# A decoder step on one core: plain float32 products in place of three split ones, a ring of four weight slots, loops written out

## The chip, the cores and the metric
The kernel runs on one core of a Trainium2 chip, as one program. TensorE multiplies and writes PSUM, VectorE and ScalarE do elementwise work, GpSimd is a fourth compute engine, and SyncE (SP) issues most of the DMA transfers. The metric is device time in microseconds. Two runs of the kernel before took 3767.76 and 3770.43 us, median 3769.1.

## The reference
It is one inference step of a decoder of two layers with width 1024, for a prompt of 1024 tokens and 8 sample sequences of one token each, so 1032 columns that share all weights. Everything is float32.

```python
for l in range(DEPTH):                      # DEPTH = 2
    h = rmsnorm(x, g_mix[l])
    if l % 2 == 0:                          # retention (4 heads) and stick-breaking attention (4 heads)
        y = concat(silu(rg) * head_layernorm(retention(q, k, v)), sb_attend(qs, ks, vs)) @ w_out
    else:                                   # Conformer: gate, 31-tap depthwise convolution, layernorm
        a, gt = split(h @ w1 + b1);  u = a * sigmoid(gt)
        y = silu(layernorm(dwconv31(u) + dwb)) @ w2 + b2
    x = x + y
    x = x + softmax((rmsnorm(x, g_cross[l]) @ wq) @ mk.T / 16) @ mv @ wo   # 4 heads, 256 memory rows
    u = rmsnorm(x, g_ffn[l]) @ w_up         # 1024 -> 2 * 2816
    gt, val = split(dwconv3(u) + dwb)
    x = x + (silu(gt) * val) @ w_down       # 2816 -> 1024
y = rmsnorm(x, g_final)
```
The samples attend over caches of their own (8 pages of 128 keys each for stick-breaking, 256 memory rows for cross-attention). Keys, values and all recurrent states are outputs too.

## The kernel before, in words
Activations are kept with features on the 128 partitions: `X` is 128 x 8 x 1032, eight chunks of 128 features, 1032 columns. A weight tile is 128 x 1024: all eight input chunks for one block of 128 output features. There are 224 tiles, in the order in which they are used: 12 for stick-breaking, 16 for retention, 8 for the output product, 8 and 8 for the query and output products of a cross-attention, 66 for a ConvFFN (44 up, 22 down), 16 and 8 for the convolution module, and then the 16 and 66 of the second layer. A product of a tile is 8 chunks (`chunk`) of 3 groups of 344 columns; the three groups fill the three PSUM banks of a set, and there are two sets, taken in turn. So a tile has 24 groups, and the 224 tiles 5376.

**Split products.** A float32 operand is held as two parts of type fp32r, the rounded value and the remainder: `Hh` and `Hl` for activations, `Wh` and `Wl` for weights, `Gh` and `Gl` for the ConvFFN's inner values. `three` (L398) issues three matmuls for every group: Wh with Hh, Wh with Hl, Wl with Hh. Other products of the kernel (scores, attention values, memory keys and values at L658 and L669, column sums at L447, L839 and L846, convolution taps at L820) are plain float32.

**Who makes the parts.** GpSimd makes the weights' (`split`, L374 to L382: a multiplication by one at L378 and a subtraction at L381, 128 x 1024 each). It waits until a tile has landed in one of two slots `wraw` and until TensorE has finished tile t-2. SP loads the next tile into a slot when the split of the tile in it is done. For activations VectorE makes the normalised chunk `hf` (L1171), ScalarE copies it to `Hh` (L867), VectorE subtracts (L1167) to get `Hl`, and only then TensorE may use that chunk (`n_lo`). After retention the same chain goes from `C` (which lies on `X`; the input is then loaded again), after the convolution from `lhf`.

**Around a norm.** When the last tile of a product is added to `X`, ScalarE squares the chunk and VectorE adds it to `acc`. After all eight, TensorE sums over partitions (L447), ScalarE takes the root, VectorE the reciprocal (L1195), and the chain above begins. `first_pair` runs the first two tiles together, four chunks apart, so that TensorE has work while chunks arrive. In the cross-attention the products that make the memory keys and values lie between the sum and the first pair.

**ConvFFN.** A section is 4 up tiles and 2 down tiles. TensorE does the up tiles of section i+1, then the down tiles of section i in 8 column blocks, each of 2 chunks. ScalarE empties a set twice per up tile (`ub` and `cb`), VectorE does two of the three taps (L1171, `cb<-ub,fp,cb`) and adds each finished block of a down product to X (`xadd`, L1167) in between. The loop goes over pairs of sections, 5 times for each layer.

**Convolution module.** For each of 8 chunks TensorE does two tiles, ScalarE the sigmoid, VectorE the gate `uu` and 24 of 31 taps into `ca`, one after another, TensorE the last 7 as products with diagonals (L820). The gate of chunk c+1 stands on VectorE behind the taps of chunk c, and TensorE needs it before it can take the sets again.

The order of work on each engine is the order in which this code is written; repeated parts are hardware loops (`Fori`). Engines wait on semaphores; at the end of a stage `end_stage` makes each wait for all.

## Time and profile before

| | |
|---|---|
| two runs, median | 3769.1 us (3767.76 and 3770.43) |
| profiled execution, span from first to last instruction | 3769.6 us (no time of its own is listed beside it) |
| TensorE busy | 3405.0 us, 90% |
| VectorE, ScalarE, GpSimd busy | 1930.9, 790.2, 1006.6 us |
| transfers | 237.74 MB, mean 63 GB/s |
| instructions | 48282 |

A matmul shows its rows in the profile under the line of the helper that issues it, so L402 stands for all tile products; the names behind it say which part is multiplied. A product of the split kind leaves one record for each of its three matmuls. The records of neighbouring matmuls overlap, so the pace is read from starts or from a run of many, not from the duration of one. The program's span and the time of a run are nearly the same.

| stage | from, to (us) |
|---|---|
| first norm, tiles 0 to 2 | 0, 79 |
| stick-breaking, four heads | 79, 364 |
| retention, four heads | 364, 746 |
| output product | 746, 840 |
| cross-attention, layer 0 | 840, 1235 |
| ConvFFN, layer 0 | 1235, 2033 |
| convolution module | 2033, 2547 |
| cross-attention, layer 1 | 2547, 2942 |
| ConvFFN, layer 1 and last norm | 2942, 3769.6 |

### The profile page before, as it was taken

The numbers are of one execution on the slowest core, as the hardware profiler recorded it, in microseconds if no ns is written. First come the engines' busy times: TensorE is split into PE (matmuls) and PEld (weight loads), VectorE is DVE, ScalarE is ACT, GpSimd is POOL, SyncE is SP. The second block draws the span as 40 slices with busy tenths as digits, with TensorE's granted clock in tenths as the row PEclk, the third lists the DMA queues.
The fourth block names the chain that finished last, engine by engine and source line by source line (L and its number), as shares of the span: only waits on it lengthen the run. The fifth ranks groups of instructions, "written<-read, shape, count | busy, mean of one in ns | idle before, by whom it ended". The sixth has DMA issues, their size and how long they took to land.

```text
span 3769.6 us, 48282 instructions
## 1 busy us (share of the span) xinstructions
PE 3405.0 (90%) x19230; PEld 3050.0 (81%) x19230; DVE 1930.9 (51%) x2589; ACT 790.2 (21%) x1024; POOL 1006.6 (27%) x452
## 2 busy tenths in 40 slices
PE   5999899699989799999997888798989799999997
PEld 5777788497849799999997777496948799999996
DVE  5443555623241655455457899833251555545546
ACT  3664111201110221121122100121120222112111
POOL 2111211040203233333332322030302233333331
PEclk9999999799979899999998999899979899999998
DMA  2001333424041111111112100003132111111111
GB/s 108 34 34 61 102 123 112 130 73 144 23 176 48 38 45 46 46 45 46 46 45 51 34 22 22 24 34 135 33 143 75 38 45 46 46 45 46 46 46 68
DMA packets 83606, 237.74 MB, mean 63 GB/s; under 512 B 15722, under 2 KB 20714, under 8 KB 81522
## 3 DMA queue, kind: packets, MB, share of 16 engines
q1 hardware_dynamic: 74962, 217.96, 17.3%
q10 hardware_dynamic: 8480, 17.32, 1.2%
q8 instruction: 137, 2.24, 0.2%
q14 instruction: 27, 0.22, 0.0%
HBM read 217.93 MB, written 17.32 MB: 62 GB/s over the span
## 4 chain that ended last, share of the span: by engine, by line
PE 76%; DVE 16%; issue 4%; ACT 2%; DMA 1%; SPq 0%; DVEq 0%; ACTq 0%
PE ps L402 59%; DVE ca L1171 7%; PE ps L751 2%; PE ps L658 2%; PE ps L715 2%; PE ps L669 1%; PE ps L689 1%; PE ps L733 1%; DVE Hl L1167 1%; DVE rst L1195 1%; PE ps L492 1%; PE ps L505 1%; DVE acc L1167 1%; PE ps L482 1%; DVE hf L1171 1%
## 5 line engine op out<-in xcount | busy, mean ns | idle before, releaser
L378 POOL TENSOR_TENSOR Wh<-wraw,con 128x1024 fp32r<-128x1024 f32 x224 | 431.8, 1928 | 2696.7 <-PE ps L402 2663.3
L402 PE MATMUL ps<-Hh,Wh 128*128 128x344 f32 x4320 | 958.1, 331 | 121.4 <-DVE Hl L1167 74.4
L402 PE MATMUL ps<-Hl,Wh 128*128 128x344 f32 x4320 | 927.0, 323 | 0.0
L402 PE MATMUL ps<-Hh,Wl 128*128 128x344 f32 x4320 | 922.0, 322 | 0.0
L402 PEld LDWEIGHTS ps<-Hh,Wh 128*128 128x128 f32 x4320 | 738.5, 191 | 163.3 <-issue 141.0
L402 PEld LDWEIGHTS ps<-Hl,Wh 128*128 128x128 f32 x4320 | 740.6, 191 | 0.0
L402 PEld LDWEIGHTS ps<-Hh,Wl 128*128 128x128 f32 x4320 | 729.7, 190 | 0.0
L1171 DVE SCALAR_TENSOR_TENSOR cb<-ub,fp,cb 128x1024 f32<-128x1024 f32 x176 | 405.5, 2304 | 572.2 <-ACT cb L867 572.2
L381 POOL TENSOR_TENSOR Wl<-wraw,Wh 128x1024 fp32r<-128x1024 f32 x224 | 574.7, 2566 | 17.6
L1167 DVE TENSOR_TENSOR X<-ps,X 128x1032 f32<-128x1032 f32 x200 | 245.8, 1229 | 351.0 <-PE ps L402 351.0
L1171 DVE SCALAR_TENSOR_TENSOR ca<-uu,cpar,ca 128x1024 f32<-128x1024 f32 x184 | 285.8, 1553 | 6.3
L402 PE MATMUL ps<-Gh,Wh 128*128 128x344 f32 x1056 | 225.7, 322 | 25.0 <-DVE X L1167 25.0
L867 ACT ACTIVATE ub<-ps 128x1032 f32<-128x1032 f32 x88 | 91.2, 1036 | 636.7 <-PE ps L402 636.7
L402 PE MATMUL ps<-Gl,Wh 128*128 128x344 f32 x1056 | 224.3, 321 | 0.0
L402 PE MATMUL ps<-Gh,Wl 128*128 128x344 f32 x1056 | 224.1, 320 | 0.0
L402 PEld LDWEIGHTS ps<-Gh,Wh 128*128 128x128 f32 x1056 | 176.3, 188 | 30.6 <-DVE X L1167 30.6
L402 PEld LDWEIGHTS ps<-Gl,Wh 128*128 128x128 f32 x1056 | 178.2, 188 | 0.0
L402 PEld LDWEIGHTS ps<-Gh,Wl 128*128 128x128 f32 x1056 | 177.2, 188 | 0.0
L867 ACT ACT_TABLE_LOAD x87 | 111.6, 1283 | 180.3 <-PE ps L402 129.2
L1450 DVE TENSOR_SCALAR qx<-ps 128x1032 f32 x16 | 19.7, 1233 | 219.5 <-PE ps L402 219.5
L867 ACT ACTIVATE Gh<-gf 128x1032 fp32r<-128x1032 f32 x44 | 47.0, 1068 | 317.5 <-DVE gf L1167 317.5
L867 ACT ACTIVATE sq<-X 128x1032 f32<-128x1032 f32 x40 | 42.5, 1066 | 328.6 <-DVE X L1167 251.8
(198 smaller groups left out, 2935.9 us busy)
## 6 DMA issues: line engine op xcount, KB each, us to landing
wraw<-in_wts SPq DMA_DIRECT2D x224, 512.0 KB, 3.3
pg<-in_ck SPq DMA_DIRECT2D x64, 256.0 KB, 2.8
pg<-in_cv SPq DMA_DIRECT2D x64, 256.0 KB, 2.8
mw<-in_memw SPq DMA_DIRECT2D x32, 512.0 KB, 3.3
cc<-in_cmk SPq DMA_DIRECT2D x16, 1024.0 KB, 6.8
cc<-in_cmv SPq DMA_DIRECT2D x16, 1024.0 KB, 5.0
X<-in_x SPq DMA_DIRECT2D x8, 1032.0 KB, 7.0
out_y<-X ACTq DMA_DIRECT2D x8, 516.0 KB, 3.0
```

Source lines behind the costliest of these rows:

```text
L378: pool.tensor_tensor(Wh[:, j, :], wraw[:, j, :], one.broadcast_to((P, 1024)), ALU.mult).then_inc(w_hi, 1)
L381: pool.tensor_tensor(Wl[:, j, :], wraw[:, j, :], Wh[:, j, :].bitcast(F32), ALU.subtract).then_inc(w_split, 1)
L402: ins = mm(o, w[:, wcol[0], wcol[1]:wcol[1] + P], r, start=first and a == 0, stop=last and a == 2)
L482: mm(ps[:, 3 + u % 2, 0:w], k_[:, j * P:(j + 1) * P], q[:, q0:q0 + w], start=True, stop=True).then_inc(ss("sb_z"), 1)
L492: ins = mm(ps[:, 5, 0:w], tri, sb["sp"][:, u % 2, 0:w], start=True, stop=lone)
L505: mm(ps[:, 6 + half, q0 - 512 * half:512], sb["svt"][:, j, :], sb["aa"][:, u % 2, 0:w], start=j == 4 * half + 3, stop=j == 0, skip_group_c ...
L658: ins = mm(ps[:, 3 + c % 3, 0:MEM], nmem["mw"][:, c % 3, k * P:(k + 1) * P], nmem["memT"][:, k, :], start=k == 0, stop=k == KC - 1)
L715: ins = mm(ps[:, 6 + dc, :], cr["mv"][:, m, (2 * hx + dc) * P:(2 * hx + dc + 1) * P], at["pT"][:, u % 2, m, :], start=m == 0, stop=m == MT ...
L751: ins = mm(ps[0:NS, 6 + h // 2, (h % 2) * HDX:(h % 2 + 1) * HDX], c3["pm"][:, m * H + h, b * NS:(b + 1) * NS], c3["cc"][:, n % RING, m, h ...
L867: ins = act.activation(out, in_, f, **kw)
L1167: ins = dve.tensor_tensor(out, a, b, op)
L1171: ins = dve.scalar_tensor_tensor(out=out, in0=in0, scalar=scalar, in1=in1, op0=op0, op1=op1)
```

## The change
The type fp32r is gone. `Hn`, `C`, `G` and the weights are float32, and each group of 344 columns is one plain matmul. `C` has a place of its own, so the input is loaded once. The weights lie in a ring `wt` of four slots; SP loads tile t when TensorE has finished tile t-4, and TensorE waits for the landing itself. GpSimd has no work. The norm writes `Hn` in one VectorE operation per chunk, and TensorE waits for that; likewise the Silu of the convolution module (`l_si`), the copies of cross-attention outputs by ScalarE (`x_oh`) and the ConvFFN's product (`f_gm`). In retention the second of the four weight loads of a head moves from behind page 1 to behind page 3 in SP's order. All `Fori` loops on all engines are Python loops.

```diff
-        x_at = top[0]
         X = keep("X", [P, KC, N])
-        Hh = keep("Hh", [P, KC, N], F32R)
-        Hl = keep("Hl", [P, KC, N], F32R)
-        wraw = keep("wraw", [P, 2, 1024])
-        Wh = keep("Wh", [P, 2, 1024], F32R)
-        Wl = keep("Wl", [P, 2, 1024], F32R)
+        Hn = keep("Hn", [P, KC, N])
+        C = keep("C", [P, KC, N])
+        wt = keep("wt", [P, WR, 1024])
         con = keep("con", [P, NCON])
         prm = keep("prm", [P, NPAR])
...
-            def weight(t, slot, first=False):
-                if not first:
-                    sp.wait_ge(w_split, t - 1)
-                load(wraw[:, slot:slot + 1, :], wts[bass.ds(t, 1)].rearrange("a p n -> p a n"), w_raw[slot])
+            def weight(t):
+                if t >= WR:
+                    sp.wait_ge(tile_done, t - WR + 1)
+                load(wt[:, t % WR, :], wts[t], w_raw[t % WR])
             def weights(t0, t1):
-                with sp.Fori(0, (t1 - t0) // 2) as i:
-                    for j in range(2):
-                        weight(2 * i + (t0 + j), j)
+                for t in range(t0, t1):
+                    weight(t)
...
-            for j in range(2):
-                weight(j, j, first=True)
-            weights(2, T_RET + 6)
+            weights(0, T_RET + 7)
...
-                    for j, behind in enumerate((1, 1, 9, 9)):
+                    for j, behind in enumerate((1, 3, 9, 9)):
                         if more and m == behind:
-                            weight(4 * i + (T_RET + 6 + j), j % 2)
-            with sp.Fori(0, H - 1) as i:
+                            weight(4 * i + (T_RET + 7 + j))
+            for i in range(0, H - 1):
                 head(i, True)
             head(H - 1, False)
-            for c in range(KC // 2):
-                sp.wait_ge(ss("c_lo"), 2 * c + 2)
-                load_x(c)
-            weights(T_OUT + 2, T_WQ0 + 2)
+            weights(T_OUT + 3, T_WQ0 + 4)
...
-            def split(t, j, landed, first=False):
-                pool.wait_ge(w_raw[j], landed)
-                if not first:
-                    pool.wait_ge(tile_done, t - 1)
-                pool.tensor_tensor(Wh[:, j, :], wraw[:, j, :], one.broadcast_to((P, 1024)),
-                                   ALU.mult).then_inc(w_hi, 1)
-                pool.wait_ge(w_hi, t + 1)
-                pool.tensor_tensor(Wl[:, j, :], wraw[:, j, :], Wh[:, j, :].bitcast(F32),
-                                   ALU.subtract).then_inc(w_split, 1)
-            pool.wait_ge(ld_con, 48)
-            for j in range(2):
-                split(j, j, 16, first=True)
-            with pool.Fori(1, NT // 2) as i:
-                for j in range(2):
-                    split(2 * i + j, j, 16 * i + 16)
...
-            def three(outs, wcol, xs, first, last):
-                for a, (w, x) in enumerate(((Wh, 0), (Wh, 1), (Wl, 0))):
-                    for o, r in zip(outs, xs[x]):
-                        ins = mm(o, w[:, wcol[0], wcol[1]:wcol[1] + P], r,
-                                 start=first and a == 0, stop=last and a == 2)
-                return ins
-            def groups(t, k):
-                return [t[:, k, g * GN:(g + 1) * GN] for g in range(GRP)]
-            def chunk(slot, s, k):
-                ins = three([ps[:, 3 * s + g, 0:GN] for g in range(GRP)], (slot, k * P),
-                            (groups(Hh, k), groups(Hl, k)), k == 0, k == KC - 1)
+            def chunk(t, s, k, src):
+                for g in range(GRP):
+                    ins = mm(ps[:, 3 * s + g, 0:GN], wt[:, t % WR, k * P:(k + 1) * P],
+                             src[:, k, g * GN:(g + 1) * GN], start=k == 0, stop=k == KC - 1)
                 if k == KC - 1:
                     ins.then_inc(tile_done, 1)
-            def tile(t, slot, s):
-                pe.wait_ge(w_split, t + 1)
+            def weights_in(t):
+                pe.wait_ge(w_raw[t % WR], 16 * (t // WR + 1))
+            def tile(t, s, src=Hn):
+                weights_in(t)
                 for k in range(KC):
-                    chunk(slot, s, k)
-            def first_pair(t, ready):
+                    chunk(t, s, k, src)
+            def first_pair(t, ready, src=Hn):
                 behind = KC // 2
-                pe.wait_ge(w_split, t + 2)
+                for s in range(2):
+                    weights_in(t + s)
                 for k in range(KC + behind):
                     if k < KC:
                         ready(k)
-                        chunk(0, 0, k)
+                        chunk(t, 0, k, src)
                     if k >= behind:
-                        chunk(1, 1, k - behind)
-            def product(t0, npairs, freed, ready):
+                        chunk(t + 1, 1, k - behind, src)
+            def product(t0, npairs, freed, ready, src=Hn):
                 for s in range(2):
                     pe.wait_ge(set_free[s], freed + 1)
-                first_pair(t0, ready)
-                with pe.Fori(1, npairs) as i:
+                first_pair(t0, ready, src)
+                for i in range(1, npairs):
                     for s in range(2):
                         pe.wait_ge(set_free[s], i + (freed + 1))
-                        tile(2 * i + (t0 + s), s, s)
+                        tile(2 * i + (t0 + s), s, src)
...
-                return lambda k: pe.wait_ge(ss("n_lo"), KC * nk + k + 1)
+                return lambda k: pe.wait_ge(ss("n_hf"), KC * nk + k + 1)
...
+            product(T_OUT, 4, F_OUT, lambda k: None, C)
...
-                    pe.wait_ge(*of_layer(l, "g_lo", 2 * i + 2))
+                    pe.wait_ge(*of_layer(l, "f_gm", 2 * i + 2))
                     for n in range(8):
                         if n % 4 == 0:
-                            pe.wait_ge(w_split, t + (n // 4 + 1))
+                            weights_in(t + n // 4)
                         pe.wait_ge(set_free[n % 2], f + (n // 2 + 1))
                         for kk in range(2):
-                            ins = three([ps[:, 3 * (n % 2) + g, 0:GN] for g in range(GRP)],
-                                        (n // 4, kk * 512 + (n % 4) * P),
-                                        [[G[:, par, kk, g * GN:(g + 1) * GN] for g in range(GRP)]
-                                         for G in (ff["Gh"], ff["Gl"])], kk == 0, kk == 1)
+                            a = kk * 512 + (n % 4) * P
+                            for g in range(GRP):
+                                ins = mm(ps[:, 3 * (n % 2) + g, 0:GN], wt[:, (t + n // 4) % WR, a:a + P],
+                                         ff["G"][:, par, kk, g * GN:(g + 1) * GN], start=kk == 0, stop=kk == 1)
                         ins.then_inc(tile_done if n % 4 == 3 else ss("f_dn"), 1)
                 for s in range(2):
                     pe.wait_ge(set_free[s], freed + 1)
                 first_pair(t0, split_ready(nk))
                 up(0, t0, freed, 2)
-                with pe.Fori(0, SEC // 2) as r:
+                for r in range(0, SEC // 2):
...
-            def norm(nk, hi=True):
+            def norm(nk):
                 act.wait_ge(ss("n_sum"), nk + 1)
                 fn(grp(nrm["rst"][:, :]), pset(0), ACT.Sqrt, ss("n_rt"), scale=1.0 / D, bias=eps)
-                if hi:
-                    for c in range(KC):
-                        act.wait_ge(ss("n_hf"), KC * nk + c + 1)
-                        fn(Hh[:, c, :], nrm["hf"][:, c % 2, :], ACT.Copy, ss("n_hi"))
...
-            def norm(nk, gcol, split=True, between=lambda c: None):
+            def norm(nk, gcol, dst=Hn, between=lambda c: None):
                 dve.wait_ge(ss("n_rt"), nk + 1)
                 dve.reciprocal(nrm["rst"][:, :], nrm["rst"][:, :]).then_inc(ss("n_rc"), 1)
                 dve.wait_ge(ss("n_rc"), nk + 1)
-                if not split:
-                    for c in range(KC):
-                        stt(X[:, c, :], X[:, c, :], prm[:, gcol + c:gcol + c + 1], nrm["rst"][:, :],
-                            ALU.mult, ALU.mult, ss("n_hf"))
-                    return
-                def lo(c):
-                    dve.wait_ge(ss("n_hi"), KC * nk + c + 1)
-                    tt_(Hl[:, c, :], nrm["hf"][:, c % 2, :], Hh[:, c, :].bitcast(F32), ALU.subtract, ss("n_lo"))
                 for c in range(KC):
-                    if c >= 2:
-                        dve.wait_ge(ss("n_lo"), KC * nk + c - 1)
-                    stt(nrm["hf"][:, c % 2, :], X[:, c, :], prm[:, gcol + c:gcol + c + 1], nrm["rst"][:, :],
+                    stt(dst[:, c, :], X[:, c, :], prm[:, gcol + c:gcol + c + 1], nrm["rst"][:, :],
                         ALU.mult, ALU.mult, ss("n_hf"))
-                    if c:
-                        lo(c - 1)
                     between(c)
-                lo(KC - 1)
...
-                        tt_(gf[:, :], cb[:, 0, :], cb[:, 1, :], ALU.mult, ss("f_gm"))
+                        tt_(ff["G"][:, par, k, :], cb[:, 0, :], cb[:, 1, :], ALU.mult, ss("f_gm"))
                         if k:
                             between(2)
-                        dve.wait_ge(*of_layer(l, "g_hi", 2 * i + (k + 1)))
-                        tt_(ff["Gl"][:, par, k, :], gf[:, :], ff["Gh"][:, par, k, :].bitcast(F32),
-                            ALU.subtract, ss("g_lo"))
...
-                with dve.Fori(0, SEC // 2) as r:
+                for r in range(0, SEC // 2):
```

How the order moves on TensorE, in the ConvFFN from an up tile's end to a down product (a row is a matmul of a line, with its output, inputs and shape; `Wh` and `Wl` are weight parts, `Gh` and `Gl` inner values, ISA and REGISTER_ALU are the loop's arithmetic and waits). Before:

```order
L402 MATMUL ps<-Hh,Wh 128x344 x3
L402 MATMUL ps<-Hl,Wh 128x344 x3
L402 MATMUL ps<-Hh,Wl 128x344 x3
L778 ISA
L781 REGISTER_ALU
L782 REGISTER_ALU
L402 MATMUL ps<-Gh,Wh 128x344 x3
L402 MATMUL ps<-Gl,Wh 128x344 x3
L402 MATMUL ps<-Gh,Wl 128x344 x3
```

And now, from the column sums of the norm over eight up tiles to the first sections' down products:

```order
L413 MATMUL ps<-acc,con 128x344 x3
L372 MATMUL ps<-Hn,wt 128x344 x192
L752 MATMUL ps<-G,wt 128x344 x48
L372 MATMUL ps<-Hn,wt 128x344 x96
L752 MATMUL ps<-G,wt 128x344 x48
```

Nine matmuls for a chunk of three groups have become three, 48 for two down tiles, and nothing stands between up and down.

On VectorE, at the first norm. Before:

```order
L1167 TENSOR_TENSOR acc<-acc,sq 128x1032 x7
L1195 RECIPROCAL rst<-rst 128x1032
L1171 SCALAR_TENSOR_TENSOR hf<-X,prm,rst 128x1032 x2
L1167 TENSOR_TENSOR Hl<-hf,Hh 128x1032
L1171 SCALAR_TENSOR_TENSOR hf<-X,prm,rst 128x1032
L1167 TENSOR_TENSOR Hl<-hf,Hh 128x1032
```

And now:

```order
L1126 COPY acc<-sq 128x1032
L1118 TENSOR_TENSOR acc<-acc,sq 128x1032 x7
L1146 RECIPROCAL rst<-rst 128x1032
L1122 SCALAR_TENSOR_TENSOR Hn<-X,prm,rst 128x1032 x8
L1126 COPY qsel<-q_61 128x8
```

The eight subtractions are gone, and the eight normalised chunks follow one another.

## Rows read from the trace of the kernel before

**Rows 1.** The page: busy time by engine, clock by fortieths, weight loads to landing.
```profile
PE 3405.0 (90%) x19230; PEld 3050.0 (81%) x19230; DVE 1930.9 (51%) x2589; ACT 790.2 (21%) x1024; POOL 1006.6 (27%) x452
...
PEclk9999999799979899999998999899979899999998
...
wraw<-in_wts SPq DMA_DIRECT2D x224, 512.0 KB, 3.3
```

**Rows 2.** The page: the chain that ended last, shares by engine.
```profile
PE 76%; DVE 16%; issue 4%; ACT 2%; DMA 1%; SPq 0%; DVEq 0%; ACTq 0%
```

**Rows 3.** TensorE's waits: who waited for whom, us in total, times, longest.
```profile
PE ps L402 <- DVE Hl L1167: 74.4, 17, 13.0
...
PE ps L402 <- DVE uu L1171: 34.3, 7, 5.6
PE ps L402 <- DVE X L1167: 25.0, 20, 1.3
```

**Rows 4.** The chain in order of time, ConvFFN: start, us, what.
```profile
1588.41 45.74 PE ps L402 x288
```

**Rows 5.** TensorE's groups by line and shape: count, busy us, mean ns, idle before.
```profile
L402 PE MATMUL ps<-Hh,Wh 128*128 128x344 f32 x4320 | 958.1, 331 | 121.4 <-DVE Hl L1167 74.4 <-DVE uu L1171 34.3 <-issue 7.5
...
L402 PE MATMUL ps<-Gh,Wh 128*128 128x344 f32 x1056 | 225.7, 322 | 25.0 <-DVE X L1167 25.0
...
L820 PE MATMUL ps<-uu,dg 128*128 128x512 f32 x224 | 99.5, 601 | 5.3 <-DVE cvo L1167 5.3
...
L669 PE MATMUL ps<-mw,memT 128*128 128x512 f32 x128 | 55.7, 593 | 2.4 <-ACT mv L867 2.4
```

**Rows 6.** Timeline of TensorE, three stretches of plain products: start, us, records.
```profile
2395.64 12.02 PE L839 MATMUL ps<-cvo,con 128*128 128x344 f32 x41
...
859.79 4.48 PE L658 MATMUL ps<-memT,mw 128*128 128x256 f32 x20
...
897.84 4.45 PE L669 MATMUL ps<-mw,memT 128*128 128x512 f32 x10
```

**Rows 7.** Timeline of all engines at a down product's third block.
```profile
1425.04 2.39 POOL L381 TENSOR_TENSOR Wl<-wraw,Wh 128x1024 fp32r<-128x1024 f32 x1
...
1425.13 3.38 DVE L1171 SCALAR_TENSOR_TENSOR cb<-ub,fp,cb 128x1024 f32<-128x1024 f32 x1 [6.48 <-ACT cb L867]
...
1429.71 1.27 DVE L1171 SCALAR_TENSOR_TENSOR cb<-ub,fp,cb 128x1024 f32<-128x1024 f32 x1
...
1429.85 0.74 PE L402 MATMUL ps<-Gh,Wh 128*128 128x344 f32 x3 [1.25 <-DVE X L1167]
```

**Rows 8.** The chain in order of time, at the ConvFFN loop's turn.
```profile
1447.18 0.73 issue
```

**Rows 9.** Two sections: window, length, busy PE PEld DVE ACT POOL, clock, DMA.
```profile
1500.00:1641.00 141.00, 137.28 (x864) 136.43 (x864) 70.36 (x72) 25.63 (x24) 51.55 (x24) 1.00 0.14 47
```

**Rows 10.** Timeline of VectorE and TensorE in the convolution, around a gate.
```profile
2139.27 29.58 DVE L1171 SCALAR_TENSOR_TENSOR ca<-uu,cpar,ca 128x1024 f32<-128x1024 f32 x17
...
2173.51 9.20 DVE L1171 SCALAR_TENSOR_TENSOR ca<-uu,cpar,ca 128x1024 f32<-128x1024 f32 x7
...
2170.33 1.22 PE L402 MATMUL ps<-Hh,Wh 128*128 128x344 f32 x3 [5.15 <-DVE uu L1171]
```

**Rows 11.** Timeline of all engines from the last additions to ConvFFN's first products.
```profile
1235.73 5.23 DVE L1167 TENSOR_TENSOR acc<-acc,sq 128x1032 f32<-128x1032 f32 x2
...
1236.66 3.21 POOL L381 TENSOR_TENSOR Wl<-wraw,Wh 128x1024 fp32r<-128x1024 f32 x1
...
1241.10 3.78 PE L447 MATMUL ps<-acc,con 128*128 128x344 f32 x6 [6.56 <-DVEq L234]
...
1254.07 2.50 DVE L1171 SCALAR_TENSOR_TENSOR hf<-X,prm,rst 128x1032 f32<-128x1032 f32 x2
...
1256.49 1.23 DVE L1167 TENSOR_TENSOR Hl<-hf,Hh 128x1032 fp32r<-128x1032 f32 x1
...
1257.87 1.20 PE L402 MATMUL ps<-Hh,Wh 128*128 128x344 f32 x3 [12.99 <-DVE Hl L1167]
```

More of the change, by code:

```diff
@@ L193, in grp @@
             return row.rearrange("p (g n) -> p g n", g=GRP)
-        w_raw = [sem("w_raw0"), sem("w_raw1")]
-        w_hi = sem("w_hi")
-        w_split = sem("w_split")
+        w_raw = [sem(f"w_raw{n}") for n in range(WR)]
         tile_done = sem("tile_done")
@@ L462, in _ @@
             pe.wait_ge(ss("sb_ev"), 1)
-            tile(T_SB + 2, 0, 0)
-            with pe.Fori(0, 2) as i:
+            tile(T_SB + 2, 0)
+            for i in range(0, 2):
                 for hh in range(2):
@@ L638, in head @@
                 end_stage(pe, end_pe, i + (E_SB + 1))
-            tile(T_RET + 3, 1, 0)
-            with pe.Fori(0, H - 1) as i:
+            tile(T_RET + 3, 0)
+            for i in range(0, H - 1):
                 head(i, True)
             head(H - 1, False)
-            product(T_OUT, 4, F_OUT, lambda k: pe.wait_ge(ss("c_lo"), k + 1))
+            product(T_OUT, 4, F_OUT, lambda k: None, C)
             end_stage(pe, end_pe, E_OUT)
@@ L826, in _ @@
             first_pair(T_W1, split_ready(3))
-            with pe.Fori(0, KC // 2 - 1) as i:
+            for i in range(0, KC // 2 - 1):
                 gated(2 * i + 1)
@@ L907, in _ @@
                 sb_evacuate(j, 0, j % 2, T_SB + j + 1)
-            with act.Fori(0, 2) as i:
+            for i in range(0, 2):
                 for hh in range(2):
@@ L1015, in _ @@
             evacuate(3, T_RET + 4)
-            with act.Fori(0, H - 1) as i:
+            for i in range(0, H - 1):
                 head(i, True)
             head(H - 1, False)
-            for c in range(KC):
-                fn(Hh[:, c, :], C[:, c, :], ACT.Copy, ss("c_hi"))
             squares(1, F_OUT)
@@ L1123, in _ @@
             norm(3)
-            with act.Fori(0, KC // 2) as i:
+            for i in range(0, KC // 2):
                 for j in range(2):
@@ L1154, in _ @@
             ffn(1, E_FF1, 5, T_FFN1, F_FF1)
-            norm(6, hi=False)
+            norm(6)
             for c in range(KC):
@@ L1234, in _ @@
             norm(0, PCOL["g_mix"])
-            with dve.Fori(0, 2) as i:
+            for i in range(0, 2):
                 for hh in range(2):
@@ L1428, in head @@
                 end_stage(dve, end_dve, i + (E_SB + 1))
[L1430 removed]
+            for i in range(0, H):
                 head(i)
[L1433 to L1437 removed]
             add_to_x(T_OUT, 1)
@@ L1446, in cross @@
                 norm(nk, PCOL["g_cross"] + KC * l, between=mk)
-                with dve.Fori(0, 4) as i:
+                for i in range(0, 4):
                     for s in range(2):
@@ L1586, in ffn @@
                 section(0, 0, freed, lambda n: None)
-                with dve.Fori(0, SEC // 2) as r:
+                for r in range(0, SEC // 2):
                     for j in (1, 2):
@@ L1653, in _ @@
             gate(0, 0)
-            with dve.Fori(0, KC // 2 - 1) as i:
+            for i in range(0, KC // 2 - 1):
                 convolve(2 * i, 0, True)
@@ L1682, in _ @@
             ffn(1, E_FF1, 5, T_FFN1, F_FF1)
-            norm(6, PCOL["g_final"], split=False)
+            norm(6, PCOL["g_final"], X)
 _OUTS = {
```

107 lines of the change are left out of this document (35 added, 72 removed).

## The prediction
> **What bounds the kernel now.** The page comes first. TensorE is busy 3405.0 of 3769.6 us, and its granted clock has the tenth 9 in nearly every slice; VectorE is busy half the span, ScalarE and GpSimd about a quarter [rows 1]. So TensorE idles 3769.6 - 3405.0 = 364.6 us in all, and no change can give back more than that unless it makes TensorE's work cheaper. The chain of waits agrees: 76% of it is TensorE, 16% VectorE, 4% time in which nothing is waited for [rows 2]. TensorE's own waits say where VectorE counts: 74.4 us for the low halves `Hl`, 34.3 us for the gate `uu` of the convolution, and 25.0 us in 20 waits for an addition to `X` in the ConvFFN [rows 3]. Everything else is the price of products.
>
> **The price of a product, split and plain.** Each group of 344 columns of a tile product costs three matmuls now and one plain one afterwards. In a steady stretch of the ConvFFN 288 matmuls take 45.74 us [rows 4]; without the overlap of the last (0.16) that is 0.1588 for each, 476 ns for three. Plain float32 products of other stages are in the trace already. The line that makes the memory values issues 64 products of 512 columns in the whole program and leaves 128 records [rows 5], so one plain product is two records. How long a record takes is read at the same width of 344 columns in the column sums behind the convolution: 41 records in 12.02 us, (12.02 - 0.45) / 40 = 289.2 ns each and 578.4 ns for a product. There the weights are a constant; where they change with every product the pace per column is the same: 20 records of 256 columns in 4.48 us are 216 ns each, 10 of 512 columns in 4.45 us are 429 ns each, all three 0.84 ns per column [rows 6]. So plain is dearer, by 578.4 - 476 = 102.4 ns for each group. There are 4320 + 1056 = 5376 groups [rows 5]: **+550 us**, if all of it lies on TensorE's path. One tile (24 groups) goes from 11.4 to 13.9 us.
>
> The Trainium skill, page "Perfetto Trace Analysis", section "Engine Utilization", gives the array's output rate as halved for FP32_LOW_HIGH. By that alone 344 columns would take 287 ns and the sum would be about -1000 us in place of +550; the trace agrees with it for one record (289 ns) and shows that a plain product is two of them.
>
> **What comes back.**
> (a) *ConvFFN.* Per 12 tiles TensorE stops three times: twice some 1.5 us where the third column block of a down product waits for its set (1.25 in the row, plus a restart with its weight load in the open), and once 0.73 us of issue at the loop's turn [rows 7, 8]. The addition comes late because the VectorE operation ahead of it takes 3.38 us, where the same one a moment later takes 1.27; a weight split of GpSimd, 2.39 us, has begun 0.09 us before it. The change leaves GpSimd no split, TensorE needs 6.9 instead of 5.7 us for the two blocks ahead, and the loop's turn is gone: 3.7 us x 10 periods = **-37**. VectorE, busy 70 us in two sections of 141 [rows 9], stays far below TensorE's new 12 x 13.9 = 166.5.
> (b) *Convolution.* TensorE has two tiles (22.8 us) and 28 records of taps (28 x 0.429 = 12.0 us) for each of eight chunks, and waits for the gate, since VectorE's 23 taps come last: 17 of them take 29.58 us (1.74 each), where 7 others take 9.20 (1.31) [rows 10]. Afterwards TensorE needs 27.8 + 12.0 = 39.8 us for a chunk; VectorE 23 x 1.31 and 4.7 between (2168.85 to 2173.51), 34.9 us. TensorE leads, and its waits for `uu` end. Six waits of 5 us (the seventh, at the first gate, stays), some 1.8 us behind each at the lower clock (a first record group of 1.22 us, against 0.74 where the clock stayed up, rows 7), and 3.4 us less for the last chunk's taps: **-45**. The 16 tiles of this stage alone bring +39, so the stage hardly changes.
> (c) *From a norm to its first products* [rows 11]. The last two additions to `acc` take 5.23 us beside a 3.21 us split of GpSimd; undisturbed, 2 x 1.25: -2.7 at five seams and -3.6 at the start, **-17**. TensorE starts at 1257.87, behind a second chunk and the first low half; it could start when the first chunk is normalised, 1254.07 + 1.29: 2.5 us at six starts (the output product behind retention and the second product of the convolution have the same chain), **-15**. And VectorE sets the pace of the first four chunks, 1.25 for `hf` and 1.23 for `Hl` against 1.43 of products; afterwards 1.25 stands against 1.74: 2.3 us at four starts (the convolution's is in b), **-9**.
> (d) *Small.* The column sums come 2.7 us earlier behind a stop of 6.56 [rows 11] and may keep the full clock: between 0 and -1.8 us at five seams, **-4**. Short waits in both attentions, whose chains lose one VectorE step or gain cover: between 0 and -15, **-10**. The rest of TensorE's idle time, for DMA, square root and reciprocal, stays.
>
> At nothing stand the loads. A slot of the ring is refilled when tile t-4 is done, three tiles or 41 us ahead, and 512 KB land in 3.3 us [rows 1]. In retention a weight load now stands behind page 3 in SP's queue and waits for the head's first tile; products of that head before it are the cover, and if it failed, VectorE's page scores would be late by a few us a head. The copies of ScalarE and subtractions of VectorE that go lie beside products, except where (c) counts them. The input is no longer loaded twice, which lay beside products too.
>
> Sum: 550 - 37 - 45 - 17 - 15 - 9 - 4 - 10 = +413. The profiled execution's span, 3769.6 us, lies between the two runs shown (3767.8 and 3770.4), so the sum stands against the median as well: **4183 us**, 11% slower.
>
> *Bounds.* What comes back lies between nothing (4320) and all 364.6 us of idle time (3955). Each of my items is read from a row, so I take 4140 to 4250 for the forecast with its small errors.
>
> **The rivals.**
> *A plain product costs one record.* Then a group costs 289 instead of 476 ns, 5376 x 187 = -1005 us. The convolution would be bound by VectorE (35 us a chunk against 26) and attention by its own chain, some +70: about 2830 us, faster. It decides from a price per group below 476 + 137 / 5.376 = 501 ns, 137 being what comes back. Against it: 128 records from 64 products of the same type. It is what the page's halved rate would give if it held for a whole product. Chance 0.02.
> *The price stays and only the stops go* (the products are lowered in some other way than those in the rows): 3769.6 - 137, about 3630. The change's order shows one float32 matmul where three stood. 0.01.
> *A tile product is dearer than a column sum.* The tap products average 99.5 / 224 = 444 ns a record [rows 5] against 429 in the dense stretch, 3.5% more; on all groups 20 ns, +108: 4290. That average holds restarts behind stops, and the dense stretches with changing weights speak against it. 0.06.
> *The stops stay.* VectorE's long operations have another cause than GpSimd, or another wait takes their place (ScalarE's emptying of a set, the ring): (a), the last-chunk part of (b) and the `acc` part of (c) fall away with half of (b), some +85: 4270. For it: the trace shows coincidence and no more. Against it: the same operations at 1.25 to 1.31 us whenever GpSimd rests. 0.07.
> *Straight-line code arrives late.* Loops give way to one long stream per engine. A stop of 3.3 us (a 512 KB landing) every 12 tiles would be +60, at every tile +740; rows 2 and 3 hold little that could be such a stop, but the code was looped there. 0.03, at 4250 and above.
>
> The forecast has the remaining 0.81, and the third and fourth rivals lie just above the range, whose upper end reaches towards them; below, half the idle time would have to vanish. A measurement of this kernel tells about 2% from no change. Slower by more: the forecast and the last three rivals, less a little for errors, 0.96. Faster by more: the first two, 0.03. Within 2%: 0.01.
>
> **What would show it.** In the profile after, tile products are 10752 records 289 ns apart; `Hl` and GpSimd's splits are gone; twelve ConvFFN tiles take about 166.5 us without a wait for `X`; VectorE's operations there take near 1.27 us, and taps 1.31; in the convolution only the first gate is waited for; TensorE's idle time falls to about 230 us. The forecast is wrong if the records are not 289 ns apart, or if that idle time stays near 365 us.

## The result: 11% slower, as forecast

The changed kernel takes **4178.9 us** (two runs, 4178.12 and 4179.69) against 3769.1: 1.1086 times the kernel before, interval 1.1054 to 1.1118. The forecast was 4183 us, 4140 to 4250. A product became dearer by more than all of TensorE's idle time could give back.

### The profile after

Tile products now stand at L372 (from the chunks `Hn` and `C`) and L752 (from `G`), column sums at L413, VectorE's operations at L1118 and L1122, tap products at L786. First the page's row of engines, TensorE's clock, the loads and the code fetches, to be held against [rows 1]:

```profile
PE 3930.1 (94%) x13854; PEld 2521.5 (60%) x13854; DVE 1475.1 (35%) x2447; ACT 670.7 (16%) x912; POOL 0.2 (0%) x4
...
PEclk9999999899989999999999999999989999999998
...
q8 instruction: 110, 1.80, 0.2%
...
wt<-in_wts SPq DMA_DIRECT2D x224, 512.0 KB, 3.5
```

TensorE is busy for 525.1 us more, and idle for 4176.4 - 3930.1 = 246.3 instead of 364.6, 118.3 less: together the span's +406.8. Every other engine has less to do than before, and that is worth something only where TensorE waited for it. The straight-line code asks for hardly any fetching.

The groups of tile products, by line and shape (count, busy us, mean ns, idle before), answer to [rows 5]:

```profile
L372 PE MATMUL ps<-Hn,wt 128*128 128x344 f32 x8256 | 2423.6, 455 | 59.9 <-DVE Hn L1122 41.2 <-ACT Hn L833 10.5 <-DVE uu L1122 4.0
L752 PE MATMUL ps<-G,wt 128*128 128x344 f32 x2112 | 614.0, 452 | 0.0
L372 PE MATMUL ps<-C,wt 128*128 128x344 f32 x384 | 111.3, 452 | 0.5 <-DVEq L228 0.5
```

8256 + 2112 + 384 = 10752 records, two for each of 5376 products. Their mean of 452 to 455 ns is the length of one record, not its pace, since neighbours overlap. The pace is in the chain in order of time (start, us, what), here in the second ConvFFN, against [rows 4]:

```profile
3340.98 27.76 PE ps L752 x96
3368.74 55.52 PE ps L372 x192
3424.26 27.76 PE ps L752 x96
```

Each row starts where the one above it ends, so nothing stops: 27.76 / 96 = 289.2 ns a record, 83.28 us for six tiles. The windows view of twelve tiles (window, length, then busy PE, PEld, DVE, ACT, POOL, clock, DMA) says the same, against [rows 9]: TensorE is busy for all of it, VectorE for 48 of 167 us.

```profile
3340.98:3507.54 166.56, 166.56 (x577) 109.44 (x577) 47.54 (x66) 21.33 (x20) 0.00 (x0) 1.00 0.13 38
```

TensorE's waits (who for whom, us in total, times, longest), against [rows 3]. The additions to `X`, 25.0 us in 20 waits before, are no longer in the list, and of the seven waits for `uu` the first alone is left:

```profile
PE ps L372 <- DVE Hn L1122: 41.2, 4, 10.6
PE ps L413 <- DVEq L228: 23.4, 6, 4.0
PE ps L413 <- DVE acc L1118: 20.7, 1, 20.7
...
PE ps L372 <- DVE uu L1122: 4.0, 1, 4.0
```

VectorE's groups with two operands in SBUF, the same counts at other means (numbers behind the count: busy us, mean ns). The kernel before, with 2304 ns for `cb`, 1553 for `ca` and 2016 for `acc`:

```profile
L1171 DVE SCALAR_TENSOR_TENSOR cb<-ub,fp,cb 128x1024 f32<-128x1024 f32 x176 | 405.5, 2304 | 572.2 <-ACT cb L867 572.2
L1171 DVE SCALAR_TENSOR_TENSOR ca<-uu,cpar,ca 128x1024 f32<-128x1024 f32 x184 | 285.8, 1553 | 6.3
L1167 DVE TENSOR_TENSOR acc<-acc,sq 128x1032 f32<-128x1032 f32 x35 | 70.5, 2016 | 1.4 <-ACT sq L867 0.4
```

And the changed kernel:

```profile
L1122 DVE SCALAR_TENSOR_TENSOR ca<-uu,cpar,ca 128x1024 f32<-128x1024 f32 x184 | 236.4, 1285 | 6.3
L1122 DVE SCALAR_TENSOR_TENSOR cb<-ub,fp,cb 128x1024 f32<-128x1024 f32 x176 | 225.5, 1281 | 1002.3 <-ACT cb L833 1002.3
L1118 DVE TENSOR_TENSOR acc<-acc,sq 128x1032 f32<-128x1032 f32 x35 | 42.9, 1227 | 1.4 <-ACT sq L833 0.5
```

The chain in the convolution goes from tile products to tap products and back with no VectorE step between them. Its period is 2443.59 - 2403.81 = 39.78 us a chunk:

```profile
2403.81 27.76 PE ps L372 x96
2431.57 12.02 PE ps L786 x28
2443.59 6.65 PE ps L372 x23
```

And VectorE's timeline of that period (start, us, what, idle before) has 23 taps in 30.33 us, 1.32 each, and 4.97 us in which VectorE waits for TensorE. In [rows 10] it was the other way round.

```profile
2407.06 30.33 DVE L1122 SCALAR_TENSOR_TENSOR ca<-uu,cpar,ca 128x1024 f32<-128x1024 f32 x23
...
2443.70 1.22 DVE L1118 TENSOR_TENSOR cvo<-ca,ps 128x1024 f32<-128x1024 f32 x1 [4.97 <-PE ps L786]
```

### The profile page after: what moved, and what is told of

The parts are those of the page before. It is cut to its first block and busy times, and to the rows that moved or that the text cites. A ratio compares the mean times of both kernels' runs of the same rounds, so it can differ in the third digit from the quotient of the medians.

```text
span 4176.4 us, 33334 instructions
## 1 busy us (share of the span) xinstructions
PE 3930.1 (94%) x13854; PEld 2521.5 (60%) x13854; DVE 1475.1 (35%) x2447; ACT 670.7 (16%) x912; POOL 0.2 (0%) x4
## 5 line engine op out<-in xcount | busy, mean ns | idle before, releaser
L372 PE MATMUL ps<-Hn,wt 128*128 128x344 f32 x8256 | 2423.6, 455 | 59.9 <-DVE Hn L1122 41.2
L372 PEld LDWEIGHTS ps<-Hn,wt 128*128 128x128 f32 x8256 | 1574.9, 191 | 899.5 <-issue 93.2
L752 PE MATMUL ps<-G,wt 128*128 128x344 f32 x2112 | 614.0, 452 | 0.0
L1122 DVE SCALAR_TENSOR_TENSOR cb<-ub,fp,cb 128x1024 f32<-128x1024 f32 x176 | 225.5, 1281 | 1002.3 <-ACT cb L833 1002.3
L752 PEld LDWEIGHTS ps<-G,wt 128*128 128x128 f32 x2112 | 401.3, 190 | 209.4
L1118 DVE TENSOR_TENSOR X<-ps,X 128x1032 f32<-128x1032 f32 x200 | 246.4, 1232 | 636.4 <-PE ps L372 353.5
L1122 DVE SCALAR_TENSOR_TENSOR ca<-uu,cpar,ca 128x1024 f32<-128x1024 f32 x184 | 236.4, 1285 | 6.3
L372 PE MATMUL ps<-C,wt 128*128 128x344 f32 x384 | 111.3, 452 | 0.5 <-DVEq L228 0.5
L833 ACT ACTIVATE cb<-ps,fp 128x1032 f32<-128x1032 f32 x88 | 106.2, 1207 | 0.0
L786 PE MATMUL ps<-uu,dg 128*128 128x512 f32 x224 | 97.6, 592 | 1.5 <-DVE cvo L1118 1.5
L372 PEld LDWEIGHTS ps<-C,wt 128*128 128x128 f32 x384 | 72.9, 190 | 38.4 <-PEq L228 0.5
L583 PE MATMUL ps<-pg,zz 128*2 128x128 f32 x512 | 67.0, 294 | 21.9 <-DMA pg<-in_cv 20.1
L786 PEld LDWEIGHTS ps<-uu,dg 128*128 128x128 f32 x224 | 42.3, 189 | 53.6 <-issue 52.3
L1118 DVE TENSOR_TENSOR ea<-zs,ps 128x512 f32<-128x512 f32 (+3 forms) x48 | 26.6, 555 | 109.6 <-PE ps L462 106.4
```

What stands on the lines that cost most here:

```text
L372: ins = mm(ps[:, 3 * s + g, 0:GN], wt[:, t % WR, k * P:(k + 1) * P], src[:, k, g * GN:(g + 1) * GN], start=k == 0, stop=k == KC - 1)
L583: ins = mm(ps[0:2, 7, h * P:(h + 1) * P], zm[:, g, b, h, :], rt["pg"][:, m % 2, n % 2, h * P:(h + 1) * P], start=(n == 0 and h == 0), stop ...
L752: ins = mm(ps[:, 3 * (n % 2) + g, 0:GN], wt[:, (t + n // 4) % WR, a:a + P], ff["G"][:, par, kk, g * GN:(g + 1) * GN], start=kk == 0, stop= ...
L786: ins = mm(ps[:, 6 + half, :], cf["dg"][:, j, n, :], cf["uu"][:, j, a:a + 512], start=n == 0, stop=n == W_PE - 1)
L833: ins = act.activation(out, in_, f, **kw)
L1118: ins = dve.tensor_tensor(out, a, b, op)
```

## The experiments

Two theories stood against each other. *Mine*: the price of a product is +550 us, and some 137 come back because GpSimd no longer holds up VectorE, because a norm reaches its first product sooner and because the loops are gone. *The rival*: the price is smaller or larger, the stops have another cause, and the agreement of the sum is luck. Each part was therefore run by itself. Runs are compared with runs of the kernel before that were taken beside them. Behind each time stands its ratio to the kernel before, with the 95% interval in brackets. For a1, b1, b2, b3 and c1 the difference is under 2%: it is small, but their intervals leave out 1.

### The price alone (a2_plain_only)

The kernel before with its tiles in float32 and one matmul where three stood. GpSimd and ScalarE still split, VectorE still makes low halves that nobody multiplies, and every loop stays.

```diff
-F32R = mybir.dt.float32r
+F32R = mybir.dt.float32
...
-                for a, (w, x) in enumerate(((Wh, 0), (Wh, 1), (Wl, 0))):
+                for a, (w, x) in enumerate(((Wh, 0),)):
...
```

> The kernel before with float32 in place of fp32r and one matmul in place of three; all splitting by GpSimd, ScalarE and VectorE and all loops stay (the low halves are then zero and are not multiplied). It prices the plain product alone. Theory: +550 for the products; the stops of the ConvFFN vanish because TensorE is later (-28), the convolution hides its 16 tiles behind VectorE (-37), retention and attention cover some (-13), the first pairs lose less to pacing (-6): about 4236 us (4220 to 4255). So the removed splitting, chains and loops are worth about 57 us of the change. Rival, the removed splitting is worth nothing on the path: 4179, as the changed kernel. Rival, a plain product is dearer than 578 ns when the split's traffic runs beside it: over 4260.

Measured 4251.2 us, ratio 1.1277 [1.126, 1.1294], at the upper edge of what was expected. The page's row of engines and TensorE's waits:

```profile
PE 3959.0 (93%) x13854; PEld 2529.0 (59%) x13854; DVE 1918.5 (45%) x2589; ACT 789.3 (19%) x1024; POOL 995.8 (23%) x452
```

```profile
PE ps L402 <- DVE uu L1171: 12.7, 6, 4.1
```

TensorE's busy time rose by 3959.0 - 3405.0 = **554 us, against 550 predicted**. That the two are so close is partly luck: the busy time of the tile products' own line (L402) rose by 527.2 us (2631.2 to 3158.4), and the rest is a matter of other products and of how records overlap. The price itself is shown by count and pace. TensorE's idle time fell by 68.7 us (span 4254.9 less 3959.0 is 295.9, against 364.6) though nothing around it was touched: the waits for `X` are gone from the list and those for `uu` shrank, because a slower product covers the same VectorE work. From the first products of a ConvFFN to the column sums behind it this kernel takes 927.8 us in the first layer and 925.2 in the second, against 781.3 and 779.0 before: 15.7 and 16.0 less than the 162.2 us that 66 tiles cost more. So the price shown in the time is 482 us, and the other edits of the change are worth 4251.2 - 4178.9 = 72 us. My expectation had put them at 57.

### GpSimd's work put back (a4_after_pool)

The changed kernel, with GpSimd doing its two operations for each tile on the plain weights, into a buffer that nobody reads. The loads wait for it, as they did before.

```diff
+        wj = keep("wj", [P, 1024])
...
+                pool.tensor_tensor(wj[:, :], wt[:, t % WR, :], one.broadcast_to((P, 1024)),
+                                   ALU.mult).then_inc(ss("p_hi"), 1)
+                pool.wait_ge(ss("p_hi"), t + 1)
+                pool.tensor_tensor(wj[:, :], wt[:, t % WR, :], wj[:, :],
+                                   ALU.subtract).then_inc(ss("p_lo"), 1)
```

> The changed kernel with GpSimd's two 128x1024 operations per tile back, into a spare buffer that nobody reads; SP also waits for them before it refills a slot. Theory (GpSimd's operations stretch VectorE's): the last two additions to acc take 5.2 us again, taps 1.55 on average instead of 1.29, cb operations 2.0 to 2.3 instead of 1.28. On the path that is 17 us at the norms and, in the convolution, VectorE's 41.4 us per chunk against TensorE's 39.8, some 12 more, 5 in retention: 4213 us (4200 to 4225). The ConvFFN stays without waits for X or nearly so, since TensorE takes 6.9 us for two blocks. Rival (VectorE's long operations had another cause, such as the split's own traffic of TensorE): durations stay at 1.28 and the time at 4179.

Measured 4212.4 us, 1.1175 [1.1159, 1.119], so GpSimd's presence costs 33.5 us even in the changed kernel. The groups, of which the last reads one operand from PSUM:

```profile
L1136 DVE SCALAR_TENSOR_TENSOR cb<-ub,fp,cb 128x1024 f32<-128x1024 f32 x176 | 400.1, 2273 | 855.9 <-ACT cb L847 855.9
L1136 DVE SCALAR_TENSOR_TENSOR ca<-uu,cpar,ca 128x1024 f32<-128x1024 f32 x184 | 285.3, 1551 | 6.3
L1132 DVE TENSOR_TENSOR X<-ps,X 128x1032 f32<-128x1032 f32 x200 | 245.9, 1229 | 587.4 <-PE ps L386 340.7 <-PE ps L766 243.9
L1132 DVE TENSOR_TENSOR acc<-acc,sq 128x1032 f32<-128x1032 f32 x35 | 70.9, 2027 | 1.3 <-ACT sq L847 0.4
```

```profile
PE ps L427 <- DVEq L229: 36.7, 6, 6.6
...
PE ps L386 <- DVE uu L1136: 12.8, 6, 4.0
```

The means of the kernel before are back to within 1.4% (2273, 1551 and 2027 against 2304, 1553 and 2016), and so are the 6.6 us stop ahead of the column sums and small waits for `uu`. No wait for `X` came back: TensorE's longer products cover it. That GpSimd's work and VectorE's long operations coincide in [rows 7] has thus become a cause. The rival "the stops stay" falls here, and with it any cause in VectorE's own work. Its price falls too: this kernel has the long operations and takes 4212 us, where that rival, which held (a) to be lost with them, said 4270. The 33.5 us are mostly in the convolution module (15.0 from column sums to column sums), in retention (5) and at the norms.

### A ring of two (a5_ring2)

The changed kernel with `WR = 2` and SP's lists of loads shifted by two tiles to match.

```diff
-WR = 4
+WR = 2
...
-            weights(0, T_RET + 7)
+            weights(0, T_RET + 5)
...
```

> The changed kernel with a ring of two weight slots in place of four, each refilled when tile t-2 is done. Theory: a tile lands in 3.5 us and TensorE needs 13.9 for the one between, so nothing waits: 4179 us (4175 to 4184). Rival, the ring of four pays at stage starts or in retention, where page loads stand ahead of weights: 4190 and above, with waits of TensorE for weights.

Measured 4179.4 us, 1.1091 [1.1074, 1.1108], and the four waits of TensorE shown above are the same but for 20.5 in place of 20.7. A tile of 13.9 us covers a landing of 3.5 with one slot in reserve, so the ring of four is worth nothing.

### The loops written out alone (a1_unrolled)

The kernel before, each of its loops on every engine as straight-line code.

```diff
-                with pe.Fori(1, npairs) as i:
+                for i in range(1, npairs):
...
-            with pool.Fori(1, NT // 2) as i:
+            for i in range(1, NT // 2):
...
```

> The kernel before with every hardware loop written out and nothing else changed. My theory: the only loop turns on TensorE's path are the ten of the ConvFFN, 0.73 us each, so 3762 us (3758 to 3766), 7 us faster. Rival, straight-line code arrives late: slower than before, by 60 us if TensorE stopped once every 12 tiles. Rival, loops cost nothing: 3769.

Measured 3759.0 us, 0.9968 [0.9956, 0.998], 10.6 us faster than the runs beside it. From first products to column sums the two ConvFFNs are 4.6 and 5.0 us shorter: 9.6 us for ten turns, of which the rows show 0.73 each as issue [rows 8]. Where the other 2.3 come from was not looked into; all other stages together give some 1.5. The chain in the first ConvFFN:

```profile
1426.22 3.52 DVE cb L1171 x2
1429.74 1.15 DVE X L1167
1430.89 0.04 issue
1430.94 62.82 PE ps L402 x396
```

What is left ahead of a run of products is VectorE's 3.5 us step and the addition, the wait that (a) names; the loop's 0.73 is not there. The rival "straight-line code arrives late" falls: it arrives sooner than a loop turns.

### The order at the third block alone (b1_xadd_first)

If TensorE waits for `X` since one long tap operation stands ahead of the addition, the addition can be put ahead of it, with GpSimd as it is. In the kernel before:

```diff
+                                if q == 3 and tap == 0:
+                                    between(0)
                                 stt(cb[:, v, 0:T], ub[:, v, tap:tap + T], fp[:, 4 * q + tap:4 * q + tap + 1],
...
-                                if q == 3 and tap == 0:
-                                    between(0)
```

> The kernel before with VectorE's addition of a down product's first block moved ahead of the tap operation that GpSimd stretches. Theory: the 20 waits of TensorE for X, 1.5 us each with their restart, go, and some 0.2 us come at the fourth block: about 3743 us (3737 to 3750). Rival: the wait only moves to the later blocks, since VectorE is late as a whole: 3765 and above.

Measured 3755.6 us, 0.9962 [0.9949, 0.9976]: about half of what I expected, and outside the range (3737 to 3750). The waits and the timeline of that place say why:

```profile
PE ps L402 <- DVE X L1167: 9.8, 20, 0.5
```

```profile
1424.73 2.41 POOL L381 TENSOR_TENSOR Wl<-wraw,Wh 128x1024 fp32r<-128x1024 f32 x1
...
1425.48 1.23 DVE L1167 TENSOR_TENSOR X<-ps,X 128x1032 f32<-128x1032 f32 x1 [7.15 <-PE ps L402]
...
1426.63 1.58 DVE L1171 SCALAR_TENSOR_TENSOR cb<-ub,fp,cb 128x1024 f32<-128x1024 f32 x1
...
1428.28 1.27 DVE L1171 SCALAR_TENSOR_TENSOR cb<-ub,fp,cb 128x1024 f32<-128x1024 f32 x1
...
1429.68 1.22 DVE L1167 TENSOR_TENSOR X<-ps,X 128x1032 f32<-128x1032 f32 x1
...
1430.96 0.73 PE L402 MATMUL ps<-Gh,Wh 128*128 128x344 f32 x3
```

The first addition comes in time. The second now stands behind two tap operations, ends at 1430.90, and TensorE starts its fourth block 0.06 us later: 20 waits of up to 0.5 us and as many restarts remain. I had looked at the block the wait was named for and not at the next one in the same queue.

### GpSimd held back at the norms alone (b2_pool_waits)

The kernel before; at each of six norms GpSimd waits with one split until the last addition to `acc`. Its own loop had to be written out for that.

```diff
+                for nk, t0 in enumerate((T_SB, T_WQ0, T_FFN0, T_W1, T_WQ1, T_FFN1)):
+                    if t == t0 + (1 if nk else 0):
+                        pool.wait_ge(ss("n_acc"), KC * (nk + 1))
...
```

> The kernel before with GpSimd's loop written out and its split at each of six norms held back until VectorE has made the last addition to acc. Theory: the additions take 1.25 us each again, 2.7 us at five norms and 3.6 at the first, 17 us in all: 3753 us (3748 to 3757), with waits of 4.0 us in place of 6.6 for the column sums. Rival: the split comes too late for the first pair and TensorE waits for weights: 3770 or more.

Measured 3754.1 us, 0.9961 [0.9948, 0.9975], as expected. The stops ahead of the column sums have the length that they have in the changed kernel, 4.0 us in place of 6.6:

```profile
PE ps L450 <- DVEq L234: 23.4, 6, 4.0
```

So the `acc` part of (c) is GpSimd's doing.

### Two more taps on TensorE alone (b3_taps9)

The kernel before with nine of the 31 taps as products, not seven.

```diff
-W_PE = 7
+W_PE = 9
```

> The kernel before with 9 of the 31 taps on TensorE in place of 7. Theory: VectorE's chunk goes from 42 us to 21 x 1.31 + 5.6 (GpSimd's stretch) + 4.7 = 37.8, TensorE's from 22.8 + 12.0 to 22.8 + 15.4 = 38.2, so the period falls by some 3.4 us in seven chunks: 3745 us (3738 to 3753). Rival: the period is set by something else than VectorE's taps (the sigmoid, the gate): 3769 or slower by the 27 us of added products.

Measured 3751.1 us, 0.9951 [0.9938, 0.9965], within the range. TensorE gets more work and the kernel gets faster, because VectorE was last there:

```profile
PE ps L402 <- DVE uu L1171: 9.3, 6, 4.1
```

### The returns without the price (c1_all)

The three edits above and the loops written out, together, with split products.

> The three edits of the kernel before together (addition first, GpSimd's splits held back at norms, 9 taps on TensorE), with all loops written out, and split products kept. Sum of the parts, 26 + 17 + 25 and 11 as measured for the loops: 3691 us (3682 to 3702), 2.1% faster than the kernel before and 12% faster than the changed one. Rival: the gains overlap (each waits on the same VectorE): 3720.

Measured **3708.1 us**, 0.9834 [0.9821, 0.9848]: the fastest kernel of this study, 61 us (1.7%) below the one before and 471 below the changed one. The single savings were 10 to 18 us each, some 57 together, so they add up. The expected time was 17 us too low and its range (to 3702) missed, mostly for b1's missing half. Its waits:

```profile
PE ps L405 <- DVE X L1170: 9.7, 20, 0.5
...
PE ps L405 <- DVE uu L1174: 7.6, 6, 4.0
```

### How far the kernel is bound by TensorE (a3_two_of_three)

The kernel before with two of the three split matmuls; the product with the weights' low half `Wl` is left out.

```diff
-                for a, (w, x) in enumerate(((Wh, 0), (Wh, 1), (Wl, 0))):
+                for a, (w, x) in enumerate(((Wh, 0), (Wh, 1))):
...
```

> The kernel before without the third matmul of every group (Wl with Hh, and Wl with Gh in the ConvFFN); the low halves of the weights are made and not used, so this part of the result is left out. It asks how far TensorE alone bounds the kernel before. Theory: 5376 x 159 ns = 853 us fewer on TensorE, of which the convolution gives back its 61 us and more (VectorE's 42 us per chunk stay) and the ConvFFN some 3 us for each of 22 down products, whose third block waits longer behind VectorE: about 3060 us (2980 to 3120). Rival, VectorE or GpSimd is nearly as busy as TensorE on the path: above 3300.

Measured 3208.0 us, 0.851 [0.8485, 0.8535]: 561 us less where I expected 710. That is outside my range (2980 to 3120) and short of the rival's 3300. The page and TensorE's longest waits:

```profile
PE 2642.7 (82%) x13854; PEld 2264.1 (71%) x13854; DVE 1961.4 (61%) x2589; ACT 782.1 (24%) x1024; POOL 1063.7 (33%) x452
```

```profile
PE ps L402 <- ACT cb L867: 98.9, 28, 8.0
PE ps L402 <- DVE Hl L1167: 78.8, 28, 13.0
PE ps L402 <- DVE uu L1171: 78.2, 7, 13.0
...
PE ps L402 <- DVE X L1167: 38.3, 22, 2.0
```

The 5376 matmuls left out are 854 us at their pace. TensorE's busy time fell by 762 only; more of the rest ran at the lower clock (the core's mean granted clock is 0.905, before 0.954), which I take to be the reason. And its idle time rose from 364.6 to 562.7: 762 - 198 = 564. The longest wait is now for ScalarE's emptying of a set into `cb`, 98.9 us, of which the kernel before has none. It is what my expectation left out. So upwards seven eighths of a product's price show in the time (550 us became 482), downwards two thirds (854 became 561).

## Why the prediction was right

*The price, right.* +550 predicted, and both of its factors measured as read. The step that decided was to count the records of a product of the same type in the trace before: 128 for 64 products. Both the pace (289.2 ns) and the count (10752) came out as forecast. The first rival, one record for a product, is refuted by the count, and the second, the price stays, by the time.

*(a), -37, right in size, but not for GpSimd's sake.* From the first products of the first ConvFFN to the column sums behind it 781.3 us became 921.8. Its 66 tiles cost 66 x 2.458 = 162.2 more, so 21.7 came back (19.6 in the second ConvFFN), and (a) with its share of the first-pair pacing had 18.5 + 2.3. The chain shows no stop in twelve tiles. The prediction named three reasons in one term: no split of GpSimd beside VectorE's operation, 6.9 in place of 5.7 us for the two blocks ahead, and the loop's turn. The runs tell them apart. In a2, with GpSimd and the loops as before, 15.7 and 16.0 us come back. In a4, with GpSimd's work but no loops, the stretches take 926.8 and 923.7 us, so 16.7 and 17.5 come back. Taking GpSimd's work away adds the last 5.0 and 2.1. So it is the slower product that ended the waits for `X`. GpSimd does lengthen the VectorE operation, as the prediction says, but in the changed kernel that operation would have been in time all the same. Whether the waits for `X` would end without GpSimd where products are split, no run shows; b1 shows that a reordering alone gets about half of (a) there.

*(b), -45, right in size, and again mostly by cover.* From the first products to the column sums that end the convolution 365.1 us became 357.2. With 39.3 for 16 tiles, 47 came back. In a2 the same stretch takes 370.2 us and in a4 367.6, so 34 of the 47 came back while GpSimd was still at work, because TensorE's dearer tiles fit under VectorE's taps. GpSimd's absence is worth 10.4 (367.6 less 357.2).

*(c), right, its `acc` part shown by b2 and a4.* The first products behind the first norm come at 33.70 instead of 39.65 us, 5.95 earlier, where 3.6 + 2.5 = 6.1 was predicted. Between the column sums and ConvFFN's first products 16.8 us became 14.1, where 2.5 was predicted. The chain at a seam of the changed kernel, against [rows 11]:

```profile
3211.28 1.23 DVE acc L1118
...
3212.60 1.23 DVE acc L1118
...
3213.98 3.68 PE ps L413 x6
...
3226.84 1.30 DVE Hn L1122
...
3228.28 2.06 PE ps L372 x3
```

*(d), wrong in both halves.* The column sums were to run at the full clock behind a shorter stop, for -4. They did not: the six records take 3.68 us, where [rows 11] has 3.78. The attentions were to give 10 and gave about 23: retention grew by 20.8 us where its 13 tiles cost 32.0, and each cross-attention lost some 6 between its two weight products (141.6 us became 135.7, and 141.8 became 135.5). In retention the page scores, which read two operands from SBUF, take 288 ns on the mean where they took 362 beside GpSimd, and I had counted GpSimd's effect on long operations alone. But retention is only 5 us longer in a4 than in the changed kernel, so GpSimd has about half of these 11 us. What gave the other half, and which step the 6 us of a cross-attention, was not tried.

The two misses of (d) have opposite signs and are 17 us in size, and the median came out 4 us below the forecast. It is therefore right by its large terms, and the last few us are a sum of small errors, in part luck. Two small terms, the 3.4 us in (b) and the 2.3 in (c), do not follow from the numbers that stand beside them. And TensorE's idle time fell to 246.3 us, not to about 230: part of what came back, some 25 us, was busy time (a price of 550 us raised it by 525 only), such as the 1.8 us of slower products that the prediction counts behind a stop.

Taken apart, the 72 us between a2 and the changed kernel are 33.5 (GpSimd, a4) and, by difference, 39 for everything else together: loops, shorter chains, the place of its own for `C`, the order of weight loads in retention. The traces of a2 and a4 place that: of the 42.9 us between their spans 14.2 lie ahead of the second norm, 14.9 in the two cross-attention stages, 7.1 in the ConvFFNs and 6.3 in the convolution module. At a norm the way from the column sums to the first products shrank by 2.4 (16.8 to 14.4), as predicted. How the rest is shared was not tried; the 10.6 us of a1 hold for the kernel with split products, whose ConvFFNs alone had 9.6 of them.

The rival "a tile product is dearer" (4290) is refuted by the gap-free rows at 289.2 ns. The 444 ns mean of the tap products did hold restarts, as argued: in the chain above 28 of them take 12.02 us, 429 ns each.

## What to carry to other kernels

Price an operation from the records that the trace already has of the same type, and count records per operation before multiplying: the mean of a record is neither its pace nor the price of a product. What an edit can give back is bounded by the bound engine's idle time and by what its restarts at the lower clock cost. Here 365 us were idle, and of the 143 us that came back (550 less the span's 407) 118 were idle time and 25 busy time. A slower product hides part of that idle time by itself: it gave back 68 us here before anything else was touched, and those must not be counted a second time for the work that was removed. Where one term names several reasons for a wait to end, each needs a run of its own: here the removal of GpSimd's work was not needed for the waits for `X`. The better change was to keep the cheap product and take the stops away one by one, and after each to ask what is next in the same queue.

## What the runs showed of the hardware

- A float32 product of 344 columns is two records 289.2 ns apart, 578 in all; one fp32r matmul of the same width runs at 158.8 (both at the full clock). Three fp32r matmuls are cheaper than one plain product, 476 against 578 ns.
- In these rows VectorE is held up by GpSimd only where both its operands are in SBUF. Beside the same GpSimd work `acc` and `cb` operations take 2.0 to 2.3 us on the mean in place of 1.23 and 1.28, while `X<-ps,X`, one operand from PSUM, has 1229 ns with GpSimd (before and in a4) and 1232 without. In b1 one ran for 1.23 us wholly inside a split of 2.41. The long means are mixtures: of the 176 `cb` operations before, the 88 that overlap an operation of GpSimd take 3.3 us on the mean, the other 88 1.27. The Trainium skill, page "SBUF — State Buffer", section "Who interferes with whom", says that a VectorE instruction with two SBUF inputs contends with a GpSimd instruction that reads SBUF, and that one with at most one does not, outside the modes that use two ports; these rows agree.
- A turn of the ConvFFN's loop shows as 0.73 us of issue on TensorE, and the ConvFFN gets shorter by 0.96 for each turn that goes. All loops of the kernel with split products cost 10.6 us, or 0.3%. In straight-line code of 33334 instructions (45052 in a1) no stop for it shows in the traces.
- A stop of 4.0 us ahead of the column sums leaves them at the lower clock as one of 6.6 did: the mean granted clock over them is 0.53 of the full one at the seam shown, close to the lower level (1.2 GHz), where it was 0.50 before (3.68 us for six records; 41 such records in a dense stretch take 12.02, [rows 6]).
